# Two weight splits for the next layer moved from the closing block of layer 1 into its expert block

## What was changed

ScalarE's two casts of next_w, and VectorE's two subtractions on it, move from the end of the closing block to the end of the expert block, behind the casts and subtractions of the four z_ring units. ScalarE's wait for the transfers of next_w (z_w_in) moves with them. What is computed, and the loads, stay as they are.

```diff
@@ expert block, ScalarE
                     for u in range(RING_Z):
                         act.wait_ge(k.first_w[u], 16 * (l + 2))
                         act.copy(k.z_ring_high[:, u, :], k.z_ring[:, u, :]).then_inc(next_hi, 1)
+                    for u in range(AHEAD):
+                        act.wait_ge(k.z_w_in[u], 16 * (k.z_units // RING_Z))
+                        act.copy(k.next_high[:, u, :], k.next_w[:, u, :]).then_inc(next_hi, 1)
@@ expert block, VectorE
+                def next_low(u):
+                    low, src, high = ((k.z_ring_low[:, u], k.z_ring[:, u], k.z_ring_high[:, u]) if u < RING_Z else
+                                      (k.next_low[:, u - RING_Z], k.next_w[:, u - RING_Z], k.next_high[:, u - RING_Z]))
+                    dve.wait_ge(next_hi, k.z_units + u + 1)
+                    dve.tensor_tensor(low, src, high.bitcast(F32), ALU.subtract).then_inc(next_lo, 1)
                 if l < L - 1:
-                    for u in range(RING_Z):
-                        dve.wait_ge(next_hi, k.z_units + u + 1)
-                        dve.tensor_tensor(k.z_ring_low[:, u], k.z_ring[:, u], k.z_ring_high[:, u].bitcast(F32),
-                                          ALU.subtract).then_inc(next_lo, 1)
+                    for u in range(RING_Z + AHEAD):
+                        next_low(u)
@@ closing block, VectorE
                 if l < L - 1:
                     x_low(NTT - 1)
 
-                    for u in range(AHEAD):
-                        dve.wait_ge(next_hi, k.z_units + RING_Z + u + 1)
-                        dve.tensor_tensor(k.next_low[:, u], k.next_w[:, u], k.next_high[:, u].bitcast(F32),
-                                          ALU.subtract).then_inc(next_lo, 1)
-
@@ closing block, ScalarE
                         act.copy(k.oT_low[:, :, rows_of[i]], k.xT[:, :, rows_of[i]]).then_inc(next_x_hi, 1)
-                    for u in range(AHEAD):
-                        act.wait_ge(k.z_w_in[u], 16 * (k.z_units // RING_Z))
-                        act.copy(k.next_high[:, u, :], k.next_w[:, u, :]).then_inc(next_hi, 1)
                     act.wait_ge(k.z_done, k.z_results + NTT)
```

## The program it belongs to

```python
def token_mixers(h, pos0, past, lw):
    z = h @ lw['w_in']
    ...

def trunk_layer(x, pos0, past, lw, w_router, b_router):
    m, st = token_mixers(x, pos0, past, lw)
    x = layer_norm(DN_ALPHA * x + m, lw['ln1_g'], lw['ln1_b'])
    f = moe_ffn(x, w_router, b_router, lw['w_gate'], lw['w_up'], lw['w_down'])
    x = layer_norm(DN_ALPHA * x + f, lw['ln2_g'], lw['ln2_b'])
    return x, st
```

## Where the time went without the edit

| | before |
|---|---|
| median of three runs | 1546.95 us (1542.83 to 1549.4) |
| the profiled execution's own time | 1546.95 us |
| span of its profile | 1545.2 us |
| TensorE matmul busy | 1430.7 us (93%) |
| VectorE busy | 801.1 us (52%) |
| ScalarE busy | 612.4 us (40%) |
| GpSimd busy | 170.3 us (11%) |
| mean granted clock of TensorE | 0.966 |

### Its profile

One profiled execution on the slowest core, in us unless ns is written; L12 is line 12 of the kernel. 1 busy time (PEld: TensorE's weight loads), 2 busy tenths in 40 slices (PEclk: granted clock), 3 DMA queues, 4 the chain that ended last, 5 costly groups with the idle time before them and its releaser, 6 DMA issues. The chain is left out here.

```text
span 1545.2 us, 23011 instructions
## 1 busy us (share of the span) xinstructions
PE 1430.7 (93%) x9168; PEld 1164.8 (75%) x9168; DVE 801.1 (52%) x1351; ACT 612.4 (40%) x1156; POOL 170.3 (11%) x152
## 2 busy tenths in 40 slices
PE   7999899999999959988699999999999998699896
PEld 6897666999997746656478966669999977476563
DVE  3224767443333767656742266674333337775566
ACT  3322568322221226556233325773222212365560
POOL 3012000000000112223112200000000001122231
PEclk9999999999999969999999998999999999799998
DMA  8244400232223759996423243012232236599963
GB/s 272 84 124 159 144 2 21 90 93 76 88 78 113 273 199 352 345 326 223 143 109 119 62 171 127 2 45 85 74 92 72 80 145 257 214 337 349 319 211 130
DMA packets 55861, 239.75 MB, mean 155 GB/s; under 512 B 11718, under 2 KB 19796, under 8 KB 45964
## 3 DMA queue, kind: packets, MB, share of 16 engines
q1 hardware_dynamic: 44716, 216.08, 39.2%
q0 software_dynamic: 11040, 22.21, 6.1%
HBM read 224.55 MB, written 34.49 MB: 168 GB/s over the span
## 5 line engine op out<-in xcount | busy, mean ns | idle before, releaser
L1435 PE MATMUL ps<-xT_high,w_high 128*128 128x288 f32 x704 | 208.0, 295 | 0.0
L1436 PE MATMUL ps<-xT_low,w_high 128*128 128x288 f32 x704 | 207.2, 294 | 0.0
L1437 PE MATMUL ps<-xT_high,w_ring_low 128*128 128x288 f32 x704 | 206.3, 293 | 0.0
L1533 ACT ACTIVATE tanh_gate<-ps 128x576 f32<-128x576 f32 x48 | 31.3, 651 | 295.0 <-PE ps L1437 295.0
L1437 PEld LDWEIGHTS ps<-xT_high,w_ring_low 128*128 128x128 f32 x704 | 132.6, 188 | 0.0
L1436 PEld LDWEIGHTS ps<-xT_low,w_high 128*128 128x128 f32 x704 | 132.5, 188 | 0.0
L1435 PEld LDWEIGHTS ps<-xT_high,w_high 128*128 128x128 f32 x704 | 132.1, 188 | 0.0
L1852 PE MATMUL ps<-down,hidT 128*128 128x512 f32 x256 | 116.8, 599 | 5.7 <-issue 3.3
L1585 DVE SCALAR_TENSOR_TENSOR branch_part<-tanh_gate,ps 128x576 f32<-128x576 f32 x32 | 24.1, 754 | 175.7 <-ACT tanh_gate L1533 175.7
L1327 POOL TENSOR_TENSOR ln_rs<-ln_mv,const 128x1 f32<-128x1 f32 (+1 forms) x20 | 17.4, 872 | 868.9 <-DVE ln_mv L1322 868.9
L557 PE MATMUL ps<-z_w_high_part,oT_low 128*128 128x454 f32 x260 | 97.2, 374 | 8.7 <-DVE z_w_ring_low L1041 8.7
(11 more groups left out here) (368 smaller groups left out, 3320.9 us busy)
## 6 DMA issues: line engine op xcount, KB each, us to landing
gate_up<-in_we SPq DMA_DIRECT2D x34, 2048.0 KB, 12.2
down<-in_we SPq DMA_DIRECT2D x32, 1024.0 KB, 9.6
w_ring<-in_wm SPq DMA_DIRECT2D x28, 640.0 KB, 4.1
z_w_ring<-in_wtm SPq DMA_DIRECT2D x30, 454.0 KB, 4.3
w_ring<-in_wm SPq DMA_DIRECT2D x16, 768.0 KB, 4.5
w<-in_w SPq DMA_DIRECT2D x2, 2048.0 KB, 9.4
sel_pages<-in_sel_pages SPq DMA_DIRECT2D x32, 128.0 KB, 2.0
win_rows<-in_win_rows SPq DMA_DIRECT2D x2, 2048.0 KB, 7.9
```

Source lines behind the costliest of these rows:

```text
L1435: pe.matmul(out, w[0], x[0], start=first, stop=False)
L1436: pe.matmul(out, w[0], x[1], start=False, stop=False)
L1437: return pe.matmul(out, w[1], x[0], start=False, stop=last)
```

## Measured

Run time went up by 0.61%.

| | before | after |
|---|---|---|
| median of 18 runs each | 1543.01 us (1537.09 to 1550.59) | 1551.03 us (1544.88 to 1558.88) |
| span of the profiled execution | 1545.2 us | 1557.7 us |
| TensorE matmul busy | 1430.7 us | 1435.5 us |

The ratio of the new kernel to the kernel before is 1.0061, 95% interval 1.0045 to 1.0078: 9.4 us slower (1543.01 x 0.0061), 6.9 to 12.0 us. The difference of the medians is 8.0 us. The record has 17 further runs of the new kernel, 1547.10 to 1559.68 us with a median of 1552.70 us; 1.0061 is the quotient of the mean of all 35 (1552.40 us) and that of the 18 runs before (1542.93 us).

The account below looks back on a forecast made before the run. The prediction took the shared end of the expert block, held until next_w lands and is processed, to bound TensorE's start. The sum 11.3 + 0.5 - 0 = 11.8 us slower gave 1558.7 us, range 1554 to 1563.

Parts of the forecast that it names:

- TensorE may begin the closing block only when every engine has come to the end of the expert block: End of layer 1's expert block: its end released TensorE's first closing matmul at 750.42; SyncE's second next_w issue began at 749.4.
- next_w lands 9.2 to 9.5 us after its issue, and the casts follow: End of expert block: next_w lands near 758.0 and 758.9, second cast ends near 759.8, second subtraction near 760.9.
- The strongest way to the other side: Loads of next_w: landed by 752, the cost is 5 us and the time 1552 us, within half a per cent (chance 0.18).
- Cost of the later start: 11.3 us: Start of the closing block: its matmuls begin near 761.7 instead of 750.4, costing 11.3 us.
- What is removed behind it is worth nothing: End of the closing block: old casts and subtractions end at 790.6, while TensorE works without a gap to 796.4; gain 0.
- 0.5 us more for a longer slow start of TensorE: Start of the closing block: TensorE's longer pause, 742 to 762, can lengthen its slow start a little; 0.5 us added.

## Review

### Why the prediction was right in its mechanism and wrong in its time

The change moved two casts and two subtractions on next_w from the end of the closing block of layer 1 to the end of the expert block before it. **The main cause of the slowdown is the wait for the transfers of next_w, which now stands in front of a point that every engine must pass.** With that wait alone added and the work left in its place, the kernel took 0.53% more (interval 0.26 to 0.81%), 8.2 us; with the work moved but the loads issued 7 us earlier, ahead of the loads of x, so that ScalarE waits only 0.26 us, it took 0.04% more (-0.18 to 0.26%).

Point by point:

- *TensorE may begin the closing block only when every engine has come to the end of the expert block, and SyncE's issues of next_w are the last thing there.* Right. In the kernel before TensorE idled 8.21 us up to 750.42, released by the block's end, though VectorE had ended at 748.35. The last to arrive was SyncE, whose second issue of next_w ended near 749.8: it waits until the last expert rows are stored, then issues the loads of x (from 746.31), then those of next_w. In the new kernel TensorE idled 18.99 us, VectorE ended last at 759.78, and TensorE started at 760.26.
- *next_w lands 9.2 to 9.5 us after its issue, and the casts follow.* Right in kind, a little too long in size: it was 8.3 to 8.7 us in the new kernel. Over the four traces with the loads of next_w behind those of x it was 8.1 to 11.4 us, and in the two with them ahead 4.5 to 5.7 us. In the new kernel they share SyncE's queue with 2.36 MB of x issued just before. The Trainium skill (DMA: Bandwidth & Descriptors, section "Anatomy of one DMA — SWDGE (gpsimd) path") gives, for a transfer issued by GpSimd, about 2.0 us plus the bytes at 436 GB/s. An estimate by that page for the two loads of next_w taken as one transfer, 0.93 MB, is 4.1 us; these loads are issued by SyncE, and in the trace of the changed kernel with early loads it took 5.6 us from the first issue (741.47) to the second landing (741.8 + 5.3), 1.5 us more.
- *The strongest way to the other side: next_w lands by 752, and the time is 1552 us.* It did not happen: it landed at 756.6 and 757.6. That its 1552 us lies closer to the measured 1551.03 us than the forecast does is luck.
- *Cost of the later start: 11.3 us.* Nearly right: 10.8 us from the last experts' matmuls to the closing block's first one. The difference is the landing (0.8 us shorter) and the release (0.48 us after VectorE's end, not 0.8), against loads issued 0.6 us later after those matmuls (10.74 us, before 10.17), and a cast and a subtraction of 0.95 and 1.10 us, where half of a pair that overlaps gave 0.90 and 1.06 us. The size itself is that of two single executions: the same stretch took 10.95 us instead of 11.91 us in another execution with the same code up to that point, and against that one the cost is 11.7 us.
- *What is removed behind it is worth nothing.* Right. The closing block lasted 47.82 us before and 47.83 us after; with that work done twice it lasted 47.86 us.
- *0.5 us more for a longer slow start of TensorE.* Not borne out. The matmuls after the pause took 0.63 us each, at a granted clock of 0.50 (1.2 GHz), and later ones 0.39 us, at 1.00 (2.4 GHz). The first eight were slow after the pauses of 8.21 us (before) and 18.99 us (after). The next eight were slow too after the pause of 18.99 us, but also after pauses of 8.65 us (loads early) and 7.25 us (work doubled at the old place), while after pauses of 8.21 us (before) and 16.25 us (wait alone) they ran at 0.39 us; so the number of slow matmuls did not follow the length of the pause. The granted clock of the closing block was 0.96 before and 0.90 after, at the same 47.8 us, since VectorE's layer norm of the first tile hides it: with the second eight fast (before) the first transposes start at 758.57, 8.15 us after the block's first matmul, having waited for VectorE, and with them slow (after) at 768.41, 8.15 us after it as well. The Trainium skill (TensorE: Matmul & The Clock Gate, section "What's actually happening") says that the number of slow matmuls at the start of a kernel differs from run to run of the same kernel; each kernel here has one trace, so no run here shows that.
- *The time, 1558.7 us, range 1554 to 1563.* Wrong: 1551.03 us. The step that failed is the base of the sum. It took the 1546.95 us of three runs as the time before; the median of 18 runs is 1543.01 us, so 3.9 of the 7.7 us were lost there. The other 3.8 us are the cost itself, 11.8 us forecast: the difference of the medians is 8.0 us, the ratio gives 9.4 us with an interval of 6.9 to 12.0 us, and the trace 10.8 us. Set on 1543.01 us, the forecast cost gives 1554.8 us, inside the range, and the 10.8 us of the trace 1553.8 us, just below it. The range was built from the uncertainty of the cost alone and left out that of the base, although single runs of the kernel before lie 13.5 us apart.

What stays open: why the medians differ by 8.0 us where the trace has 10.8 us. Part of it is the choice of runs: the means of the 35 runs after and the 18 before differ by 9.5 us (1552.40 against 1542.93 us). The interval of the ratio holds 10.8 us, and the stretch in which the traces have it varies by 1 us by itself, so noise is enough for the rest, but no run here shows that. It is open as well how much of the shorter landing with early loads comes from their place ahead of x and how much from the moment of issue, as both changed together.

### What to carry to other kernels

Before moving work ahead of a point where all engines meet, ask when its data lands: on one side of that point the work filled idle time of ScalarE and VectorE, on the other a transfer issued as the last thing of the block held TensorE back 8 us longer. If such a move is wanted, issue the loads first; ahead of the loads that only the next block needs, the same move cost nothing that could be measured (0.04%, at most 0.26%). And a range for a time needs the spread of the base in it as well as that of the change: here the base was 3.9 us off after three runs, as much as the forecast cost was off against the medians.

### What was not expected of the hardware

Two executions differ by several microseconds in stretches that no edit touched. GpSimd's ten ln_rs operations of layer 2 (five in the layer norm ahead of its experts, five in the one behind them) mark the stretch of its experts. Before, in two windows of layer 2 (count, ns min/median/max, first and last start):

```profile
L1327 POOL TENSOR_TENSOR ln_rs<-ln_mv,const x5: 976/980/983, 1276.8 to 1301.8; 128x1 f32<-128x1 f32 x4, 64x1 f32<-64x1 f32 x1
...
L1327 POOL TENSOR_TENSOR ln_rs<-ln_mv,const x5: 536/543/566, 1520.9 to 1537.9; 128x1 f32<-128x1 f32 x4, 64x1 f32<-64x1 f32 x1
```

After:

```profile
L1327 POOL TENSOR_TENSOR ln_rs<-ln_mv,const x5: 978/982/982, 1285.0 to 1310.0; 128x1 f32<-128x1 f32 x4, 64x1 f32<-64x1 f32 x1
...
L1327 POOL TENSOR_TENSOR ln_rs<-ln_mv,const x5: 537/545/567, 1533.4 to 1550.5; 128x1 f32<-128x1 f32 x4, 64x1 f32<-64x1 f32 x1
```

And the changed kernel with the loads of next_w issued ahead of those of x:

```profile
L1327 POOL TENSOR_TENSOR ln_rs<-ln_mv,const x5: 978/981/985, 1272.3 to 1297.3; 128x1 f32<-128x1 f32 x4, 64x1 f32<-64x1 f32 x1
...
L1327 POOL TENSOR_TENSOR ln_rs<-ln_mv,const x5: 536/545/567, 1512.8 to 1529.8; 128x1 f32<-128x1 f32 x4, 64x1 f32<-64x1 f32 x1
```

From the first to the last of the ten that is 261.1, 265.5 and 257.5 us. Between the spans of before and after, this stretch adds 4.4 us, the part of layer 2 ahead of it takes 1.7 us less (from 798.24 to 1276.8, and from 808.09 to 1285.0), and layer 1 up to its last experts' matmuls takes 0.9 us less; with the 10.8 us of the change this makes the 12.5 us by which the spans differ, to 0.1 us. What makes these stretches differ is not shown. A difference of two spans is therefore a poor measure of such a change. The two windows around the changed place are a better one, but not exact: the closing block repeated to 0.04 us in five of the six traces (47.82 to 47.86 us; 47.61 us in the sixth), while the approach took 11.91 and 10.95 us with the same code, as SyncE could issue the loads of x 4 us sooner in the one than in the other.
